# Latent attention: the rotary keys kept in two zero-padded tiles, so that the rotary score products take 128 rows instead of 64

## The chip, the cores and the metric

The kernel runs on one core of a Trainium2 chip. The metric is the device time of one execution in microseconds (us); the kernel before takes 5176.0 us in the median of three runs (5172.26 to 5176.6). Five engines work side by side, each through its own queue: PE (TensorE, the matrix products; its weight loads stand in the profile as PEld), DVE (VectorE), ACT (ScalarE), POOL (GpSimd) and SP (SyncE, which issues the transfers here). They wait for one another by semaphores. A measurement of this kernel can tell two versions apart if their times differ by about 0.2%, some 10 us.

## The reference

The program is a chain of two blocks on 512 tokens of width 1024. The first has a chunked attention, a state space mixer, attention to a memory and a layer of experts. The second has two layers, each with a gated delta rule, latent attention, a state space duality mixer and an MLP. The change is in the latent attention of the second block, which runs twice, once per layer:

```python
def mla_mixer(cq, ckv, k_rope, cos, sin, q_norm_g, w_uq, kv_norm_g, w_ukv):
    q = (rmsnorm(cq, q_norm_g) @ w_uq).reshape(Bsz, S, H, MLA_NOPE + MLA_ROPE)      # H = 8, 128 + 64
    q_nope, q_pe = jnp.split(q, [MLA_NOPE], axis=-1)
    q_pe = apply_rope(q_pe, cos[:, :, None, :], sin[:, :, None, :])
    kv = (rmsnorm(ckv, kv_norm_g) @ w_ukv).reshape(Bsz, S, H, MLA_NOPE + MLA_V)
    k_nope, v = jnp.split(kv, [MLA_NOPE], axis=-1)
    k_pe = apply_rope(k_rope, cos, sin)                                             # one for all heads
    def attend(args):
        qn, qp, blk = args
        sc = (jnp.einsum('bqhd,bkhd->bhqk', qn, k_nope) + jnp.einsum('bqhr,bkr->bhqk', qp, k_pe))
        sc = jnp.where(kpos[None, :] <= qpos[:, None], sc * scale, -jnp.inf)
        return jnp.einsum('bhqk,bkhd->bqhd', jax.nn.softmax(sc, axis=-1), v)
```

A score is thus the sum of two products, one over the 128 channels of a head without position and one over its 64 rotary channels. The rotary key is the same for all eight heads.

## The kernel before, in words

Tokens lie along the free axis and channels along the 128 partitions. The latent attention has three stages, and between two stages all engines meet at a barrier; the wait for it stands at line 60 of the helper that ends a stage.

The first stage, "mla_up", makes the queries, keys and values by products in three passes (L103 to L105 in `product`: high times high, high times low, low times high). It leaves the unturned rotary queries in `rotated` (four tiles, each with two heads: the even head in partitions 0 to 63, the odd one in 64 to 127), and the rotary key in `latents(6)`, which the trace calls `small`. The weights of the layer hold that key's 64 columns twice, so that partitions 64 to 127 of the tile repeat partitions 0 to 63, and each head finds a copy in the partitions of its queries. The eight value tiles lie in `scratch` (0 to 6) and `spare[:, 1, :]` (the eighth).

The second stage, L2552 to L2582, prepares the attention. It turns the five rotary tiles: PE multiplies each by the constant `swap` (L2560), DVE multiplies that by the sine (L2579) and the tile by the cosine (L2580), and adds the two (L2582). Beside it PE transposes the eight value tiles (L2565) and ACT copies them to `vals` (L2572), which the trace calls `mla_v`.

The third stage is `attention` (L956), with 32 jobs: eight heads by four blocks of 128 queries. Job j = 4h + q has q + 1 blocks of keys, so 128, 256, 384 or 512 columns. PE's order is written out by hand. For each job it makes the scores (L1021: first the product over 128 rows, then the rotary one over 64 rows, both 32-bit floats and each issued as two matrix instructions, into one bank), then a quarter of the products of one of the eight gate tiles that are computed beside the attention (`GateBeside.pe`, six products of 512 columns, L103 to L105), then the transposes of the probabilities of job j - 2 (L993), and a part of the product with the values for the head before (L1003). DVE adds the mask (L1054), takes the row maximum (L1057), and divides the probabilities of the job before by their sum (L1039, L1043); ACT takes the exponentials (L1090). Gate tile f takes jobs 4f to 4f + 3. There is one bank for all gate tiles, so DVE must have evicted tile f - 1 (L924, issued on DVE at the beginning of job 4f, that is behind L1043 of job 4f - 2) before PE begins tile f with its L103 of job 4f. The lines of the score products are these, in `scores` (L2584) and in `attention`:

```python
            return [(qT[:, h, qs], k_of(h)[:, ks]), (rotated[r, h // 2, qs], latents(6)[r, ks])]
                    for n, (a, b) in enumerate(pairs):
                        last = nc.tensor.matmul(score_banks[j % 3][:, 0:keys(q) * P], a, b, start=(n == 0), stop=(n == len(pairs) - 1))
```

Here `r` is the half of the partitions that belongs to the head.

Of the kernel before, what the change touches and what calls it, by code (L numbers as in the profile page):

```python
# [14 lines left out]
P = 128  # L15
# [2503 lines left out]
def latent_attention(nc, dram, layer, qT, latents, yT, xn, col, cst, ones, weights, rstd, banks, ident, scratch, tools, spare, cosT, sinT):  # L2519


    with ExitStack() as held:
# [27 lines left out]
        pr = sb("mla_probs", [P, 3, T])  # L2550

        with stage(nc, "mla_swapped mla_turned mla_copied mla_rotated dve_step") as (block, swapped, turned, copied, rotated_one, dve_step):  # L2552
            turning = [latents(6)] + [rotated[:, f, :] for f in range(4)]

            @block.tensor
            def _(pe):
                for n, x in enumerate(turning):
                    if n >= 3:
                        pe.wait_ge(rotated_one, n - 2)
                    nc.tensor.matmul(banks[4 + n % 3], cst("swap"), x, start=True, stop=True).then_inc(swapped, 1)  # L2560
                for c in range(8):
                    if c >= 4:
                        pe.wait_ge(copied, c - 3)
                    for t in range(TT):
                        last = nc.tensor.transpose(banks[c % 4][:, t * P:(t + 1) * P], v_of(c)[:, t * P:(t + 1) * P], ident)  # L2565
                    last.then_inc(turned, 1)

            @block.scalar
            def _(act):
                for c in range(8):  # L2570
                    act.wait_ge(turned, c + 1)
                    nc.scalar.copy(vals[:, :, c * P:(c + 1) * P], tiles4(banks[c % 4])).then_inc(copied, 1)  # L2572

            @block.vector
            def _(dve):
                link = Chain(dve, dve_step)
                for n, x in enumerate(turning):
                    dve.wait_ge(swapped, n + 1)
                    nc.vector.tensor_tensor(pr[:, n % 2, :], banks[4 + n % 3], sinT, ALU.mult).then_inc(rotated_one, 1)  # L2579
                    link(nc.vector.tensor_tensor(x, x, cosT, ALU.mult))  # L2580
                    dve.wait_ge(rotated_one, n + 1)
                    link(nc.vector.tensor_tensor(x, x, pr[:, n % 2, :], ALU.add))  # L2582

        def scores(h, qt):  # L2584
            r = slice(64 * (h % 2), 64 * (h % 2) + 64)
            qs, ks = slice(qt * P, (qt + 1) * P), slice(0, (qt + 1) * P)
            return [(qT[:, h, qs], k_of(h)[:, ks]), (rotated[r, h // 2, qs], latents(6)[r, ks])]
# [526 lines left out]
```

## Time and profile before

| what | value |
|---|---|
| median of three runs | 5176.0 us (5172.26 to 5176.6) |
| the profiled execution, its own time | 5178.97 us |
| its span, from the first to the last instruction | 5177.1 us |
| PE busy | 4973.1 us, 96% of the span |
| PEld busy | 4028.3 us, 78% |
| DVE busy | 2890.4 us, 56% |
| ACT busy | 1804.5 us, 35% |
| POOL busy | 701.9 us, 14% |
| mean granted clock of PE | 0.981 |

The span and the execution's own time differ by 1.9 us, which lie outside the first and last instruction. PE is busy nearly all the time, by modelled ends of its instructions: matrix products overlap in the array, so a busy PE may still be slower than it could be. How fast it really goes is read from the distance between the starts of two neighbouring instructions. The granted clock is given as a share of 2.4 GHz; 0.5 is 1.2 GHz.

### The profile page before, as it was taken

What the parts mean: (1) busy time and instruction counts of PE and PEld (TensorE: products, weight loads), DVE (VectorE), ACT (ScalarE), POOL (GpSimd) and SP (SyncE); (2) the same over time, 40 slices, a digit from 0 to 9 for tenths busy, and PEclk for the clock granted to TensorE, in tenths of its full rate; (3) what the DMA queues carried; (4) which work ended last, traced back from release to release, by engine and by line L of the source; (5) the groups of instructions that cost most, each with busy time, mean ns of one, the idle gap of its engine ahead of it and who ended that gap; (6) DMA issues with size and microseconds to landing.
All of it is one profiled execution on the core that took longest, in us unless ns stands there. A gap on an engine that the chain in (4) does not pass through costs nothing. (4 is left out here: it accounts for less than half of the span.)

```text
span 5177.1 us, 62482 instructions
## 1 busy us (share of the span) xinstructions
PE 4973.1 (96%) x24184; PEld 4028.3 (78%) x24184; DVE 2890.4 (56%) x5294; ACT 1804.5 (35%) x2840; POOL 701.9 (14%) x494
## 2 busy tenths in 40 slices
PE   8879999999999999999999999999989999999999
PEld 6438688888887888878887677888878876777887
DVE  6676568888303444466546555544474465565433
ACT  3314433333322222233333334343333333343422
POOL 4641002222240000001300001000003100011000
PEclk9989999999999999998999999999989999999999
DMA  2012133555545555531022121322210221112222
GB/s 106 25 45 96 47 116 112 186 187 187 181 154 213 195 193 192 193 122 37 1 90 70 53 78 49 106 94 98 90 49 1 76 74 59 65 58 103 93 98 82
DMA packets 231733, 527.60 MB, mean 102 GB/s; under 512 B 19600, under 2 KB 89488, under 8 KB 230032
## 3 DMA queue, kind: packets, MB, share of 16 engines
q1 hardware_dynamic: 231440, 523.61, 29.5%
q8 instruction: 194, 3.18, 0.2%
q14 instruction: 99, 0.81, 0.1%
HBM read 448.03 MB, written 75.50 MB: 101 GB/s over the span
## 5 line engine op out<-in xcount | busy, mean ns | idle before, releaser
L552 DVE TENSOR_TENSOR weight_low<-ring,weight_high 128x1024 fp32r<-128x1024 f32 (+2 forms) x606 | 709.5, 1171 | 1231.9 <-PE banks L105 1166.2
L540 ACT CAST weight_high<-ring 128x1024 fp32r<-128x1024 f32 (+2 forms) x728 | 729.5, 1004 | 547.1 <-PE banks L105 519.1
L103 PE MATMUL banks<-x_high,weight_high 128*128 128x512 f32 x1856 | 751.6, 405 | 26.8 <-DVE weight_low L552 17.1
L552 POOL TENSOR_TENSOR weight_low<-ring,weight_high 128x1024 fp32r<-128x1024 f32 x122 | 298.5, 2448 | 3310.0 <-PE banks L105 2155.6
L105 PE MATMUL banks<-x_high,weight_low 128*128 128x512 f32 x1856 | 728.6, 393 | 0.0
L104 PE MATMUL banks<-x_low,weight_high 128*128 128x512 f32 x1856 | 728.2, 392 | 0.0
L103 PEld LDWEIGHTS banks<-x_high,weight_high 128*128 128x128 f32 x1856 | 351.5, 189 | 139.9 <-issue 44.8
L103 PE MATMUL banks<-xn_high,weight_high 128*128 128x512 f32 x1024 | 410.8, 401 | 0.7 <-ACT hT L1744 0.7
L104 PEld LDWEIGHTS banks<-x_low,weight_high 128*128 128x128 f32 x1856 | 352.0, 190 | 75.8 <-issue 6.7
L105 PEld LDWEIGHTS banks<-x_high,weight_low 128*128 128x128 f32 x1856 | 351.4, 189 | 75.4
L103 PE MATMUL banks<-act_high,weight_high 128*128 128x512 f32 x1024 | 399.5, 390 | 5.6 <-DVE act_low L1976 5.6
L105 PE MATMUL banks<-xn_high,weight_low 128*128 128x512 f32 x1024 | 399.5, 390 | 0.0
L104 PE MATMUL banks<-act_low,weight_high 128*128 128x512 f32 x1024 | 399.1, 390 | 0.0
L105 PE MATMUL banks<-act_high,weight_low 128*128 128x512 f32 x1024 | 399.1, 390 | 0.0
L104 PE MATMUL banks<-xn_low,weight_high 128*128 128x512 f32 x1024 | 398.8, 389 | 0.0
L1947 ACT CAST act_high<-activations 128x512 fp32r<-128x512 f32 x126 | 78.9, 626 | 489.1 <-PE banks L105 485.2
L1855 DVE TENSOR_SCALAR first_hot<-iota,spare,rstd 128x128 f32<-128x128 f32 x512 | 187.9, 367 | 73.3 <-ACT rstd L1769 57.1
L103 PEld LDWEIGHTS banks<-act_high,weight_high 128*128 128x128 f32 x1024 | 192.7, 188 | 46.2 <-issue 6.4
L105 PEld LDWEIGHTS banks<-xn_high,weight_low 128*128 128x128 f32 x1024 | 192.2, 188 | 41.5
L105 PEld LDWEIGHTS banks<-act_high,weight_low 128*128 128x128 f32 x1024 | 192.6, 188 | 40.3
L104 PEld LDWEIGHTS banks<-act_low,weight_high 128*128 128x128 f32 x1024 | 192.8, 188 | 40.0
L103 PEld LDWEIGHTS banks<-xn_high,weight_high 128*128 128x128 f32 x1024 | 192.7, 188 | 36.0 <-ACT hT L1744 0.9
(633 smaller groups left out, 9107.9 us busy)
## 6 DMA issues: line engine op xcount, KB each, us to landing
ring<-in_peer_u SPq DMA_DIRECT2D x128, 512.0 KB, 3.4
ring<-in_peer_v SPq DMA_DIRECT2D x128, 512.0 KB, 3.4
acts<-dot_act SPq DMA_DIRECT2D x128, 256.0 KB, 2.0
gates<-gate_block SPq DMA_DIRECT2D x64, 512.0 KB, 4.6
ring<-in_w_up SPq DMA_DIRECT2D x64, 512.0 KB, 3.2
ring<-in_w_down SPq DMA_DIRECT2D x64, 512.0 KB, 3.2
activations<-acts SPq DMA_DIRECT2D x126, 256.0 KB, 3.7
gates_in<-gates SPq DMA_DIRECT2D x126, 256.0 KB, 3.9
```

The source lines that it names most:

```text
L103: nc.tensor.matmul(out, w_high, x_high, start=start, stop=False)
L104: nc.tensor.matmul(out, w_high, x_low, start=False, stop=False)
L105: return nc.tensor.matmul(out, w_low, x_high, start=False, stop=stop)
L540: self.nc.scalar.copy(self.wH[:, g % HIGHS, 0:kc * P], self.ring[:, g % SLOTS, 0:kc * P]).then_inc(self.high_made, 1)
L552: ops.tensor_tensor(self.wL[:, g % LOWS, 0:kc * P], self.ring[:, g % SLOTS, 0:kc * P], self.wH[:, g % HIGHS, 0:kc * P].bitcast(F32), ALU.s ...
L1855: v.tensor_scalar(hotA[:, m % HOTS, k, :], iota, first[:, n:n + 1], gateT[:, n:n + 1], ALU.is_equal, ALU.mult)
L1947: nc.scalar.copy(aH[:, n % 2, :], weighed_tile(n)).then_inc(act_high, 1)
```

## The change

The rotary key is split into two tiles of 128 partitions. `latents(6)` keeps the turned key in partitions 0 to 63 and gets zeros in 64 to 127; a new tile, `odd_key`, has zeros in 0 to 63 and the turned key in 64 to 127. The rotary product of a head then takes all 128 rows of its query tile, of which the other head's half meets zeros; even heads take `latents(6)`, odd heads `odd_key`. `odd_key` lies in `spare[:, 1, :]`, where the eighth value tile was, so that tile is now transposed first (`order`), and DVE waits for this transpose before it writes there. The sine product of the key goes to a third row of `pr` and its addition is left to the end of the stage, where it is made in two halves of 64 partitions; two memsets write the zeros.

```diff
-        with stage(nc, "mla_swapped mla_turned mla_copied mla_rotated dve_step") as (block, swapped, turned, copied, rotated_one, dve_step):
+        first_sines, odd_key = pr[:, 2, :], spare[:, 1, :]
+
+        with stage(nc, "mla_swapped mla_turned mla_copied mla_rotated dve_step split_step") as (
+                block, swapped, turned, copied, rotated_one, dve_step, split_step):
             turning = [latents(6)] + [rotated[:, f, :] for f in range(4)]
+            order = (7, *range(7))
...
-                for c in range(8):
-                    if c >= 4:
-                        pe.wait_ge(copied, c - 3)
+                for n, c in enumerate(order):
+                    if n >= 4:
+                        pe.wait_ge(copied, n - 3)
                     for t in range(TT):
-                        last = nc.tensor.transpose(banks[c % 4][:, t * P:(t + 1) * P], v_of(c)[:, t * P:(t + 1) * P], ident)
+                        last = nc.tensor.transpose(banks[n % 4][:, t * P:(t + 1) * P], v_of(c)[:, t * P:(t + 1) * P], ident)
                     last.then_inc(turned, 1)
...
-                for c in range(8):
-                    act.wait_ge(turned, c + 1)
-                    nc.scalar.copy(vals[:, :, c * P:(c + 1) * P], tiles4(banks[c % 4])).then_inc(copied, 1)
+                for n, c in enumerate(order):
+                    act.wait_ge(turned, n + 1)
+                    nc.scalar.copy(vals[:, :, c * P:(c + 1) * P], tiles4(banks[n % 4])).then_inc(copied, 1)
...
                     dve.wait_ge(swapped, n + 1)
-                    nc.vector.tensor_tensor(pr[:, n % 2, :], banks[4 + n % 3], sinT, ALU.mult).then_inc(rotated_one, 1)
+                    sines = first_sines if n == 0 else pr[:, n % 2, :]
+                    nc.vector.tensor_tensor(sines, banks[4 + n % 3], sinT, ALU.mult).then_inc(rotated_one, 1)
                     link(nc.vector.tensor_tensor(x, x, cosT, ALU.mult))
                     dve.wait_ge(rotated_one, n + 1)
-                    link(nc.vector.tensor_tensor(x, x, pr[:, n % 2, :], ALU.add))
+                    if n > 0:
+                        link(nc.vector.tensor_tensor(x, x, pr[:, n % 2, :], ALU.add))
+                link = Chain(dve, split_step)
+                x, second = latents(6), slice(64, P)
+                dve.wait_ge(turned, 1)
+                nc.vector.memset(odd_key[0:64, :], 0.0)
+                link(nc.vector.tensor_tensor(odd_key[second, :], x[second, :], first_sines[second, :], ALU.add))
+                nc.vector.tensor_tensor(x[0:64, :], x[0:64, :], first_sines[0:64, :], ALU.add)
+                nc.vector.memset(x[second, :], 0.0)
 
         def scores(h, qt):
-            r = slice(64 * (h % 2), 64 * (h % 2) + 64)
             qs, ks = slice(qt * P, (qt + 1) * P), slice(0, (qt + 1) * P)
-            return [(qT[:, h, qs], k_of(h)[:, ks]), (rotated[r, h // 2, qs], latents(6)[r, ks])]
+            return [(qT[:, h, qs], k_of(h)[:, ks]), (rotated[:, h // 2, qs], (odd_key if h % 2 else latents(6))[:, ks])]
```

The instructions of the attention stage stand in the same order as before; only the rows and the tile of the rotary product differ. In the stage ahead of it, the order on DVE changes. These are DVE's last rows of that stage in the kernel before, from the turning of the last rotary query tile to the barrier (L60) and the first instruction of the attention. The semaphores in brackets bear the names that an earlier stage gave to their numbers.

```order
L2580 TENSOR_TENSOR mla_rotated<-mla_rotated,cosT 128x512
L2582 TENSOR_TENSOR mla_rotated<-mla_rotated,mla_probs 128x512 [waits mix_in_pre0_added,mix_in_pre0_summed]
L60 UNCONDITIONAL_BRANCH [waits mix_in_pre0_summed]
L1033 UNCONDITIONAL_BRANCH [waits barrier_Pool_Activation_PE_DVE_SP_release]
L1054 SCALAR_TENSOR_TENSOR scratch<-banks,consts_sb 128x128 [waits inputs_loaded]
```

And these are DVE's rows in the same place now.

```order
L2584 TENSOR_TENSOR mla_rotated<-mla_rotated,cosT 128x512
L2587 TENSOR_TENSOR mla_rotated<-mla_rotated,mla_probs 128x512 [waits mix_in_pre0_added,mix_in_pre0_summed]
L2591 MEMSET spare 64x512 [waits made,mix_in_pre0_summed]
L2592 TENSOR_TENSOR spare<-small,mla_probs 64x512
L2593 TENSOR_TENSOR small<-small,mla_probs 64x512 [waits mix_in_pre0_rooted]
L2594 MEMSET small 64x512
L60 UNCONDITIONAL_BRANCH
L1033 UNCONDITIONAL_BRANCH [waits barrier_Pool_Activation_PE_DVE_SP_release]
```

Four instructions on 64 partitions stand between the last addition of the queries and the barrier, and the addition of the key on 128 partitions, which was the third instruction of the stage, is gone from its head.

On PE in the same stage, before, from the five products with `swap` to the transposes of the value tiles (`scratch` and, last, `spare`):

```order
L2560 MATMUL banks<-small,consts_sb 128x512
L2560 MATMUL banks<-mla_rotated,consts_sb 128x512 x2
L2560 MATMUL banks<-mla_rotated,consts_sb 128x512 [waits mix_in_pre0_added] x2
L2565 MATMUL banks<-ident,scratch 128x128 x16
L2565 MATMUL banks<-ident,scratch 128x128 [waits ident_made]
```

And now:

```order
L2563 MATMUL banks<-small,consts_sb 128x512
L2563 MATMUL banks<-mla_rotated,consts_sb 128x512 x2
L2563 MATMUL banks<-mla_rotated,consts_sb 128x512 [waits mix_in_pre0_added] x2
L2568 MATMUL banks<-ident,spare 128x128 x4
L2568 MATMUL banks<-ident,scratch 128x128 x12
```

The eighth value tile (`spare`) is transposed first, and the others move back by one place.

## Rows read from the trace of the kernel before

**Rows 1.** Busy time and clock in the two attention stages (layer 0, layer 1):

```profile
core 0: us, PE busy (x) PEld busy (x) DVE busy (x) ACT busy (x) POOL busy (x), PEclk, DMA share, GB/s
2879.60:3003.20 123.60, 123.13 (x560) 83.13 (x560) 59.22 (x143) 43.55 (x112) 0.00 (x0) 0.96 0.10 35
4323.60:4445.60 122.00, 121.66 (x560) 82.13 (x560) 59.24 (x143) 43.48 (x111) 0.00 (x0) 0.97 0.10 35
```

**Rows 2.** What PE waited for in the first attention stage:

```profile
engine line waited for: us in total, times, longest us
PE banks L1021 <- PEq L60: 3.3, 1, 3.3
PE banks L103 <- DVE gdn_v L924: 0.3, 1, 0.3
```

**Rows 3.** PE in time order, jobs 23 to 25: start, us, engine, line:

```profile
2964.57 1.02 PE L1021 MATMUL banks<-mla_c,gdn_v 128*128 128x512 f32 x2
2965.52 1.12 PE L1021 MATMUL banks<-small,mla_rotated 64*128 64x512 f32 x2
2966.57 0.50 PE L103 MATMUL banks<-x_high,weight_high 128*128 128x512 f32 x1
2966.91 0.40 PE L104 MATMUL banks<-x_low,weight_high 128*128 128x512 f32 x1
2967.14 0.40 PE L105 MATMUL banks<-x_high,weight_low 128*128 128x512 f32 x1
...
2968.73 0.39 PE L1021 MATMUL banks<-hT,gdn_v 128*128 128x128 f32 x2
...
2969.46 0.50 PE L103 MATMUL banks<-x_high,weight_high 128*128 128x512 f32 x1
2969.80 0.40 PE L104 MATMUL banks<-x_low,weight_high 128*128 128x512 f32 x1
...
2971.95 0.60 PE L1021 MATMUL banks<-hT,gdn_v 128*128 128x256 f32 x2
...
2973.44 0.39 PE L104 MATMUL banks<-x_low,weight_high 128*128 128x512 f32 x1
```

**Rows 4.** PE's weight loads ahead of the two score products of job 23:

```profile
2964.46 0.30 PEld L1021 LDWEIGHTS banks<-mla_c,gdn_v 128*128 128x128 f32 x2
...
2965.52 0.29 PEld L1021 LDWEIGHTS banks<-small,mla_rotated 64*128 64x128 f32 x2 [0.76 <-issue]
```

**Rows 5.** PE in the memory attention, where every product has 128 rows:

```profile
563.02 1.03 PE L1021 MATMUL banks<-qkT,mqT 128*128 128x256 f32 x4
563.88 0.38 PE L993 MATMUL banks<-ident,scratch 128*128 128x128 f32 x2
564.10 1.02 PE L1009 MATMUL banks<-turned_probs,mv 128*128 128x512 f32 x2
564.96 1.03 PE L1021 MATMUL banks<-qkT,mqT 128*128 128x256 f32 x4
```

**Rows 6.** DVE between jobs 23 and 24 of the first attention stage:

```profile
2966.68 0.69 DVE L1054 SCALAR_TENSOR_TENSOR scratch<-banks,consts_sb 128x512 f32<-128x512 f32 x1 [2.22 <-PE banks L1021]
...
2968.53 0.68 DVE L924 TENSOR_TENSOR gdn_v<-banks,rstd 128x512 f32<-128x512 f32 x1
```

**Rows 7.** The second layer's first eviction of a gate tile, DVE:

```profile
4338.62 0.69 DVE L924 TENSOR_TENSOR gdn_v<-banks,rstd 128x512 f32<-128x512 f32 x1
```

**Rows 8.** The product that waits for it, PE:

```profile
4339.45 0.47 PE L103 MATMUL banks<-x_high,weight_high 128*128 128x512 f32 x1 [0.28 <-DVE gdn_v L924]
```

**Rows 9.** DVE in the preparing stage of layer 0:

```profile
2868.93 0.69 DVE L2579 TENSOR_TENSOR mla_probs<-banks,sinT 128x512 f32<-128x512 f32 x1 [3.55 <-PE banks L2560]
2869.54 0.68 DVE L2580 TENSOR_TENSOR small<-small,cosT 128x512 f32<-128x512 f32 x1
2870.25 0.69 DVE L2582 TENSOR_TENSOR small<-small,mla_probs 128x512 f32<-128x512 f32 x1
2870.98 0.69 DVE L2579 TENSOR_TENSOR mla_probs<-banks,sinT 128x512 f32<-128x512 f32 x1
...
2878.45 0.69 DVE L2582 TENSOR_TENSOR mla_rotated<-mla_rotated,mla_probs 128x512 f32<-128x512 f32 x1
```

**Rows 10.** The zero memset of line 2263: duration ns min/median/max, starts, form:

```profile
L2263 DVE MEMSET cum<- x2: 485/485/485, 2306.8 to 3752.3; 128x512 f32 x2
```

**Rows 11.** The copy of line 2273, on 64 partitions, same columns:

```profile
L2273 DVE COPY small<-scratch x2: 423/424/425, 2319.7 to 3765.3; 64x512 f32<-64x512 f32 x2
```

## The prediction, as it was put on record before the run

> **What bounds the kernel now.** I read the table of stages first. In both attention stages PE is busy 123.13 of 123.60 us and 121.66 of 122.00 us, while DVE is busy 59 us and ACT 44 us [rows 1]: the reader is to see that PE alone sets the length of these stages. The table of waits agrees. Once the first stage has begun, PE waits for another engine a single time, 0.3 us, before L103; its other entry is the 3.3 us until the barrier opens at the start [rows 2]. So anything that PE does faster inside the stage is a gain, up to the point where one of its waits comes back.
>
> Busy time hides how fast PE goes, so next I read distances between starts. Without a change of rows the memory attention gives the pace [rows 5]: four instructions of 256 columns take 563.88 - 563.02 = 0.86 us, 0.215 each; two of 128 columns 0.22 us, 0.11 each; two of 512 columns 0.86 us, 0.43 each. The gate products follow at 2967.14 - 2966.91 = 0.23 us [rows 3]. Each job has two score products of two instructions each. At that pace a job of 512 columns would need 4 x 0.43 = 1.72 us from its first score product to L103, and 0.23 more to L104: 1.95 us. It takes 2966.91 - 2964.57 = 2.34 us, 0.39 more. A job of 128 columns should take 4 x 0.11 + 0.23 = 0.67 us and takes 2969.80 - 2968.73 = 1.07 us, 0.40 more; one of 256 columns should take 4 x 0.215 + 0.23 = 1.09 us and takes 2973.44 - 2971.95 = 1.49 us, 0.40 more [rows 3]. The excess does not grow with the columns, so it is a price per change and not per element.
>
> In the job of 512 columns it splits thus: 0.95 us from the first product to the rotary one against 0.86 (0.09 over), 1.05 us from there to L103 against 0.86 (0.19 over), and 0.34 us from L103 to L104 against 0.23 (0.11 over) [rows 3]. The weight loads show why [rows 4]: the load of the 128-row product starts at 2964.46, 0.11 us ahead of its product, under the one before; the load of the 64-row product starts at 2965.52, with its product, after 0.76 us in which the loader stood idle. So about 0.22 us is two weight loads that stand bare, and about 0.18 us is the array running empty ahead of each.
>
> One rule of the Trainium skill names this: the page TensorEngine Tiling (Array Packing), section Key Properties, says that a change of the tiling mode drains the engine. The trace agrees, with 0.09 and 0.08 us beyond the loads; no other number here depends on it.
>
> **The change part by part.** *The rotary products on 128 rows.* Same instructions, same columns, no change of rows on either side. I take the whole excess as removed: 64 jobs (32 in each layer) x 0.40 = 25.6 us. The few jobs at 1.2 GHz would give somewhat more; I leave that out.
>
> A rule that speaks against this stands in the page TensorE: Matmul & The Clock Gate, section Part 3 (packing small matmuls): a weight load overlaps a running product only when its row group differs. By it the wider load would still stand bare and only the 0.18 us would go, 64 x 0.18 = 11.5 us instead of 25.6. Rows 4 speak against it, where a load on all rows runs under a product on all rows; I give that outcome a place among the rivals.
>
> *The eviction of the gate tile, a wait that comes back.* PE may begin gate tile f only when DVE has evicted tile f - 1. Let 0 be the start of job 23, at 2964.57. DVE's chain starts with the mask of job 23 at 2.11 [rows 6], 0.04 after the modelled end of the rotary pair (0.95 + 1.12 = 2.07, rows 3), and runs without a gap through the maximum, the reciprocal and the division to L924, which ends at 2968.53 + 0.68, that is 4.64. In the new kernel the rotary pair would start at 0.86 and last as long as its 128-row neighbour, 1.02, so it ends at 1.88: DVE gains only 0.19 us and L924 ends at 4.45. In the second layer L103 starts 0.14 us after L924's end (4339.45 against 4338.62 + 0.69) [rows 7, 8], so L103 of job 24 can start at 4.59. PE itself would be there at 1.95 + 1.82 + 0.44 = 4.21 (the 1.82 is 2968.73 - 2966.91, which stays). So it waits 0.38 us, say 0.4, at each of 7 tile boundaries in each layer: 14 x 0.4 = 5.6 us given back. The first boundary of a layer waits 0.3 us already; I price its growth like the others. Below, this term can be nothing, if DVE's chain shortens as much as PE's; above, I allow twice the sum. Behind L103 on PE stand only its own gate products; the transposes of job 22 come after them and their input was divided before the eviction began, so nothing else is held up.
>
> *The split key.* DVE ends the preparing stage: its last addition starts at 2878.45 [rows 9], and PE then waits for the barrier [rows 2]. Removed from DVE's queue: one linked addition, 2870.98 - 2870.25 = 0.73 us. Added at the end: one linked addition on 64 partitions, one unlinked (at the pace of 2869.54 - 2868.93 = 0.61), and two memsets. The trace has no addition on 64 partitions. The copy on 64 partitions with 512 columns takes 0.42 us [rows 11], the addition on 128 partitions 0.69 [rows 9]; I take the latter's price, as it is the same operation. A memset of 128 x 512 takes 0.485 us [rows 10]; half of that would be the lower end for 64 partitions, and I take the full price. So 0.73 + 0.61 + 2 x 0.49 - 0.73 = 1.6 us per layer; with the lower ends 0.42 + 0.42 + 0.24 + 0.24 - 0.73 = 0.6 us. All of it lies on the path, since PE has no work before the barrier: 3.2 us for both layers, 1.2 at the least. The new wait for the first transposes costs nothing: these are over long before DVE gets there, as only the swaps stand ahead of them.
>
> *The new order of the transposes* is the same work for PE and ACT, and both end ahead of DVE: nothing.
>
> *The clock.* PE's idle time ahead of the attention grows from 3.3 to 4.9 us. The granted clock of 0.96 and 0.97 [rows 1] stands for 0.04 x 123.6 x 2 = 9.9 us and 0.03 x 122.0 x 2 = 7.3 us at 1.2 GHz. How these stretches move I can't tell from one execution; I put zero, with 3 us to either side over the two layers and what follows.
>
> **The sum.** 25.6 - 5.6 - 3.2 = 16.8 us. The profiled execution took 5178.97 us (span 5177.1 and 1.9 outside it), which would become 5162.2. It lies 3.0 us above the median of 5176.0, so against the median the forecast is 5159.2, say 5159 us.
>
> **The rivals.**
> *A. The eviction holds up nothing.* For it: PE waited there once in 32 jobs [rows 2]. Against it: the chain from mask to eviction has no slack and starts from the same product. Price: the 5.6 us stay, 5153.6 us. Chance 0.15.
> *B. The wider loads stand bare.* Then 11.5 us are saved and 3.2 paid; PE being slower, the eviction takes back about nothing: 5176.0 - 8.3 = 5167.7 us. Rows 4 and the even pace of rows 5 speak against it. Chance 0.10.
> *C. The rows are not the cause,* but that the second product has other tiles or adds into the same bank. Then only the key's price is left: 5179.2 us, no change that can be told. In rows 5 the tiles change without a gap, which speaks against it. Chance 0.06.
> *D. Slower: the longer idle time holds the clock down.* The place is the start of the attention in each layer, where PE now stands still for 4.9 us. Each us at 1.2 GHz costs half a us of work. To be slower by over 0.2% (10.4 us) it has to eat 16.8 + 10.4 = 27.2 us, so 54 us more at 1.2 GHz, 27 per layer on top of today's 9.9 and 7.3. With 30 more in each layer the time would be 5176.0 - 16.8 + 30 = 5189 us. PE is without a gap once it has started, and now gets back to full clock within 10 us [rows 1]; a small chance, 0.05.
>
> **How the numbers follow.** The forecast has 0.64; its own range is 5153 to 5166. The whole range reaches from A with 2 us of clock, 5152, to the forecast with twice the eviction's price and 3 us of clock, 5159.2 + 5.6 + 3 = 5168, which takes in B; I say 5169. Faster by over 0.2%, about what a measurement of this kernel can tell from no change, means below 5165.6. The forecast gives 0.60 of its 0.64 to that, A all its 0.15, B 0.02: 0.77. Within 0.2%: 0.04 of the forecast, 0.08 of B and all 0.06 of C: 0.18. Slower: D, 0.05.
>
> **What would show it.** In the new profile, job 23 should take 1.95 us from its first score product to L104, with all score loads at 128 rows and started ahead of their products. The table of waits should show L103 waiting for L924 some 14 times, 0.3 to 0.8 us each; if it shows one or none, A holds. The stages should last some 10 us less each. PE's wait for the barrier ahead of them should be near 4.9 us; DVE's last four rows there show the prices of the 64-partition operations. Rotary loads that still start with their products would make the forecast wrong (B), and so would a granted clock below 0.9 in the stage (D).

## The result, and the profile after

The changed kernel takes 5151.24 us (median of 6 runs, 5149.14 to 5156.43) beside 5176.3 us for the kernel before (6 runs): a ratio of 0.9953, with a 95% interval of 0.9943 to 0.9962. That is 25.1 us less. The forecast was 16.8 us less, 5159 us, and its range began at 5152: the direction was right, the gain half as large again, and the time falls just below the range. The profiled execution took 5149.14 us, with a span of 5147.2 us.

The table of stages, now over the attention of each layer from its first product to the last mix; the row's columns are those of [rows 1]:

```profile
2879.40:2992.00 112.60, 110.02 (x560) 85.59 (x560) 59.01 (x143) 43.80 (x112) 0.00 (x0) 0.98 0.11 38
4305.80:4419.00 113.20, 110.16 (x560) 85.73 (x560) 58.97 (x143) 44.24 (x113) 0.00 (x0) 0.98 0.11 38
```

The same 560 instructions of PE take about 11 us less in the first layer than in [rows 1]. PE in time order, job 23 and the head of job 24, as in [rows 3]:

```profile
2955.39 1.02 PE L1021 MATMUL banks<-mla_c,gdn_v 128*128 128x512 f32 x2
2956.26 1.02 PE L1021 MATMUL banks<-spare,mla_rotated 128*128 128x512 f32 x2
2956.71 0.80 PE L103 MATMUL banks<-x_high,weight_high 128*128 128x512 f32 x1
2957.35 0.40 PE L104 MATMUL banks<-x_low,weight_high 128*128 128x512 f32 x1
...
2960.00 0.47 PE L103 MATMUL banks<-x_high,weight_high 128*128 128x512 f32 x1 [0.22 <-DVE gdn_v L924]
```

From the first score product to L104 the job takes 2957.35 - 2955.39 = 1.96 us, where it took 2.34. The last row is L103 of job 24, and it waits for the eviction. The weight loads of job 23, as in [rows 4]:

```profile
2955.28 0.30 PEld L1021 LDWEIGHTS banks<-mla_c,gdn_v 128*128 128x128 f32 x2
2955.83 0.19 PEld L1021 LDWEIGHTS banks<-spare,mla_rotated 128*128 128x128 f32 x1 [0.24 <-issue]
```

The first load of the rotary product now runs at 2955.83, 0.43 us ahead of its product. The table of waits of the first attention stage, as in [rows 2]:

```profile
PE banks L1021 <- PEq L60: 5.6, 1, 5.6
PE banks L103 <- DVE gdn_v L924: 2.0, 7, 0.7
```

PE waits for the eviction at each of the 7 tile boundaries, where it waited once, and 5.6 us for the barrier, where it waited 3.3. The wait for the barrier was foreseen at 4.9 us; PE also ends its transposes 0.5 us sooner behind the first product with `swap` (8.0 us instead of 8.5). DVE's end of the preparing stage, with the form of each operation:

```profile
2876.63 0.48 DVE L2591 MEMSET spare<- 64x512 f32 x1 [0.16 <-DVE mla_rotated L2587]
2877.13 0.69 DVE L2592 TENSOR_TENSOR spare<-small,mla_probs 64x512 f32<-64x512 f32 x1
2877.85 0.68 DVE L2593 TENSOR_TENSOR small<-small,mla_probs 64x512 f32<-64x512 f32 x1
2878.68 0.48 DVE L2594 MEMSET small<- 64x512 f32 x1
```

Both kinds cost on 64 partitions what they cost on 128 [rows 9, 10]: 0.48 us a memset, 0.69 an addition.

The lengths of the parts, from the starts of four instructions in each trace: the first product with `swap`, the first score product, the first product of the output (which follows an idle time of 4.6 us), and the end of the span. "Between" runs from there to layer 1's first `swap`, "rest" from layer 1's first output product to the span's end. All in us.

| trace | preparation 0 | attention 0 | between | preparation 1 | attention 1 | rest |
|---|---|---|---|---|---|---|
| before | 11.90 | 128.02 | 1304.03 | 11.90 | 126.56 | 726.90 |
| after | 13.63 | 116.62 | 1296.15 | 13.64 | 116.78 | 724.54 |

The four edited stages hold 11.40 + 9.78 - 1.73 - 1.74 = 17.7 us of the gain, near the 16.8 of the sum. The rest of the 29.9 us between these two spans lies where nothing was edited: 7.9 us between the layers, 2.4 us in the rest, and 2.0 us ahead of the first preparation (2867.79 us before, 2865.84 after), where the change can't have acted.

Part of the 17.7 us is the granted clock. These are stretches around the start of the first attention, at 2879.69 us in the kernel before:

```profile
2877.34:2879.34 2.00, 0.00 (x0) 0.00 (x0) 1.77 (x3) 0.00 (x1) 0.00 (x0) 1.00 0.00 0
2879.70:2889.50 9.80, 9.80 (x22) 6.42 (x22) 1.78 (x6) 2.33 (x5) 0.00 (x0) 0.50 0.30 107
```

And at 2879.47 us in the changed kernel:

```profile
2877.45:2879.47 2.02, 0.00 (x1) 0.03 (x1) 1.53 (x3) 0.04 (x1) 0.00 (x0) 0.50 0.00 0
2879.47:2884.28 4.81, 4.81 (x13) 3.98 (x14) 0.58 (x2) 1.74 (x3) 0.00 (x0) 0.50 0.59 218
2884.28:2891.47 7.19, 7.19 (x28) 4.92 (x27) 3.57 (x10) 1.46 (x5) 0.00 (x0) 1.00 0.00 0
```

The figure ahead of the last two is PE's granted clock. In the kernel before it is still 1.00 in PE's idle time and 0.50 for the first 9.8 us of the attention. In the changed kernel, where PE stands idle for longer, it has fallen to 0.50 while PE still waits, and is back at 1.00 after 4.8 us of the attention: two of the microseconds at 1.2 GHz lie where PE has no work, and cost nothing.

### The profile page after: what moved, and what is told of

The parts are those of the page before. It is cut to its first block and busy times, and to the rows that moved or that the text cites. A ratio compares the mean times of both kernels' runs of the same rounds, so it can differ in the third digit from the quotient of the medians.

```text
span 5147.2 us, 62486 instructions
## 1 busy us (share of the span) xinstructions
PE 4939.9 (96%) x24184; PEld 4029.3 (78%) x24184; DVE 2903.8 (56%) x5300; ACT 1800.2 (35%) x2840; POOL 704.3 (14%) x494
## 3 DMA queue, kind: packets, MB, share of 16 engines
q1 hardware_dynamic: 231440, 523.61, 29.9%
## 5 line engine op out<-in xcount | busy, mean ns | idle before, releaser
L103 PE MATMUL banks<-x_high,weight_high 128*128 128x512 f32 x1856 | 758.7, 409 | 30.2 <-DVE weight_low L552 17.1
L104 PE MATMUL banks<-x_low,weight_high 128*128 128x512 f32 x1856 | 727.0, 392 | 0.0
L103 PEld LDWEIGHTS banks<-x_high,weight_high 128*128 128x128 f32 x1856 | 351.3, 189 | 123.1 <-issue 26.8
L104 PEld LDWEIGHTS banks<-x_low,weight_high 128*128 128x128 f32 x1856 | 351.3, 189 | 82.0 <-issue 10.6
L103 PE MATMUL banks<-xn_high,weight_high 128*128 128x512 f32 x1024 | 410.5, 401 | 0.7 <-ACT hT L1744 0.7
L103 PE MATMUL banks<-act_high,weight_high 128*128 128x512 f32 x1024 | 399.0, 390 | 5.6 <-DVE act_low L1976 5.6
L104 PE MATMUL banks<-act_low,weight_high 128*128 128x512 f32 x1024 | 399.0, 390 | 0.0
L104 PE MATMUL banks<-xn_low,weight_high 128*128 128x512 f32 x1024 | 398.9, 390 | 0.0
L103 PEld LDWEIGHTS banks<-act_high,weight_high 128*128 128x128 f32 x1024 | 192.6, 188 | 46.4 <-issue 6.4
L104 PEld LDWEIGHTS banks<-act_low,weight_high 128*128 128x128 f32 x1024 | 192.5, 188 | 40.1
L103 PEld LDWEIGHTS banks<-xn_high,weight_high 128*128 128x128 f32 x1024 | 192.8, 188 | 36.3 <-ACT hT L1744 0.9
```

The lines of the kernel that those rows point to most:

```text
L103: nc.tensor.matmul(out, w_high, x_high, start=start, stop=False)
L104: nc.tensor.matmul(out, w_high, x_low, start=False, stop=False)
```

## The experiments

**The kernel before, once more.** No edit. It asks whether the part outside the stages is chance.

> The kernel before, unchanged, for a second trace and a clock for each run. Of the 29.8 us between the two profiled executions, the two attention stages and the stages ahead of them hold 17.7 us (11.4 and 9.8 us less in the attention, 1.7 us more in each preparation); 12.1 us lie elsewhere, mostly where a stretch at 1.2 GHz is shorter or missing. Theory 1 (where such stretches fall elsewhere is chance and differs from run to run): this trace shows the stretches elsewhere in other places and lengths than the first one, their sum moving by several us, and the median over many runs is within 3 us of 5176. Theory 2 (they belong to the program): the same stretches as in the first trace, among them the one of some 10 us at 3183 us and the one at 3866 us.

Measured: 5179.87 us beside 5180.8, ratio 0.9998 (0.9989 to 1.0007). The stages are 11.89, 128.26, 11.89 and 128.15 us, the part between them 1303.80, and the rest 729.61 us instead of 726.90. Its second attention is 1.6 us longer than in the first trace; against this trace the edited stages of the changed kernel gain 280.2 - 260.7 = 19.5 us and not 17.7.

**The changed kernel, twice more.** No edit.

> The changed kernel, unchanged, timed in 5 rounds beside the one before. Theory 1: the gain over many runs comes down from 25 us towards the 17.7 us of the stages, to 17 to 21 us (ratio 0.9960 to 0.9967), and the trace has other stretches at 1.2 GHz than the first. Theory 2: the gain stays at 24 to 27 us (0.9948 to 0.9954), and the stretch at about 3183 us is missing again.

Measured: 5159.47 us beside 5180.8, ratio 0.9959 (0.9945 to 0.9972).

> The changed kernel once more, on the chip of the two others. If what lies outside the stages is chance, the gain against the kernel before is 17 to 22 us, and the trace has the attention at 116.5 to 117 us and the preparation at 13.63 us again, with stretches at 1.2 GHz elsewhere that differ from the first trace. If 25 us is what the change is worth, it comes out at 24 to 27 us.

Measured: 5150.95 us beside 5178.43, ratio 0.9953 (0.9940 to 0.9966). The three measurements agree within their intervals; by the medians the change is worth 25.1, 21.3 and 27.5 us. All three traces have preparations of 13.63 to 13.64 us and attentions of 116.5 to 116.8 us. The part between the layers does differ: 1296.15 and 1296.49 us in the first and third, 1302.86 in the second. One place where it differs is a stretch of some 10 us in the duality stage of layer 0. First the kernel before, then the changed kernel in its first and its second trace; PE's granted clock is again the figure ahead of the DMA share and GB/s, here 0.52, 1.00 and 0.53:

```profile
3183.60:3193.80 10.20, 10.20 (x36) 7.50 (x36) 2.90 (x5) 5.33 (x18) 3.98 (x4) 0.52 0.01 2
```

```profile
3171.00:3181.20 10.20, 9.82 (x56) 6.61 (x55) 4.96 (x7) 8.18 (x26) 5.83 (x5) 1.00 0.01 2
```

```profile
3175.00:3185.20 10.20, 10.20 (x36) 7.31 (x36) 3.11 (x5) 5.10 (x17) 3.78 (x4) 0.53 0.01 2
```

The same program at the same place goes at 1.2 GHz in one execution, with 36 products, and at 2.4 GHz in another, with 56. So neither theory held in full: the stretches do move between executions of one kernel, but the gain did not come down to the 17.7 us of the stages.

The clock of every execution says how much of this is chance. The kernel before has a mean granted clock of 0.9803 over 87 executions (0.979 to 0.983), the changed kernel 0.9823 over 16 (0.980 to 0.984). The shares of the clock that were not granted, 0.0197 x 5176 = 102 us and 0.0177 x 5151 = 91 us, differ by 11 us. This is an estimate, since a low clock in idle time costs nothing, but it is a difference between the kernels and not between two single executions.

**The split alone.** The rotary products take 64 rows of the two tiles:

```diff
+            r = slice(64 * (h % 2), 64 * (h % 2) + 64)
             qs, ks = slice(qt * P, (qt + 1) * P), slice(0, (qt + 1) * P)
-            return [(qT[:, h, qs], k_of(h)[:, ks]), (rotated[:, h // 2, qs], (odd_key if h % 2 else latents(6))[:, ks])]
+            return [(qT[:, h, qs], k_of(h)[:, ks]), (rotated[r, h // 2, qs], (odd_key if h % 2 else latents(6))[r, ks])]
```

> The key is split into two tiles as in the changed kernel, but the rotary products still take 64 rows. If the 64-row products are the whole gain and the preparation the whole loss, the preparation takes 1.7 us more in each layer and each job of 512 columns still 2.34 us from its first score product to L104: 5176 + 3.5 = 5179.5 us, 3 to 5 us slower. If the two tiles themselves (other addresses, no repeated key) have a part in the gain, the attention stages are shorter than 128 us and the time is below the kernel before. If the longer idle time ahead of the attention moves the stretches at 1.2 GHz for the better all through the rest, it is 3 to 8 us faster.

Measured: 5179.76 us beside 5180.8, ratio 1.0002 (0.9993 to 1.0011). The preparations take 13.63 us as in the changed kernel, the attentions 125.76 and 128.23 us as before. Job 23 shows the price of the change of rows again:

```profile
2963.43 1.02 PE L1021 MATMUL banks<-mla_c,gdn_v 128*128 128x512 f32 x2
2964.39 1.12 PE L1021 MATMUL banks<-spare,mla_rotated 64*128 64x512 f32 x2
2965.44 0.53 PE L103 MATMUL banks<-x_high,weight_high 128*128 128x512 f32 x1
2965.80 0.40 PE L104 MATMUL banks<-x_low,weight_high 128*128 128x512 f32 x1
```

It is 2965.80 - 2963.43 = 2.37 us with the new tiles and the old rows, against 1.96 with the new rows. So rows are the cause, not tiles or banks. Beyond them the attention gains by the clock: with the old rows the first attention is 2.3 us shorter than before, at a clock of 0.80 over its first 12 us instead of 0.59, and the second is not (0.57). The 3.5 us that the preparations lose can't be told from nothing in the total.

**The eviction earlier.** In the changed kernel, DVE evicts gate tile f at the end of job 4f + 3, ahead of L1039 and L1043 of the job before:

```diff
-        if f and quarter == 0:
-            self.evict(dve, f - 1)
...
+    def dve_mid(self, dve, j):
+        f, quarter = divmod(j, 4)
+        if quarter == 3 and f < DC - 1:
+            self.evict(dve, f)
...
+                if beside:
+                    beside.dve_mid(dve, j)
                 if j:
                     normalize(j - 1)
```

> The changed kernel with one more change: DVE evicts gate tile f at the end of job 4f + 3, ahead of the reciprocal and the division of the job before, and not after them. If the chain from mask to eviction is what L103 waits for, the waits before L103 (7 in the first attention stage, 2.0 us in sum) go to 0 to 0.3 us and the kernel gains 3 to 5 us against the changed one. If the division that is moved back by 0.7 us holds up the transposes instead, L993 shows waits on DVE and nothing is gained.

Measured: 5149.97 us beside 5180.8, ratio 0.9939 (0.9925 to 0.9952), 9.5 us below the changed kernel in the same rounds, with intervals that overlap. The attentions take 113.72 and 112.79 us, 2.7 and 4.0 us less than in the changed kernel's trace of these rounds. The waits of its first attention stage (the new lines move L1021 to L1024):

```profile
PE banks L1024 <- PEq L60: 5.6, 1, 5.6
PE banks L103 <- DVE gdn_v L924: 0.2, 1, 0.2
```

The seven waits are one. The same edit in the kernel before:

> The kernel before, with the earlier eviction alone. If the wait for the eviction is made by the faster rotary products, as the prediction had it, there is little to gain here: the one wait of 0.3 us in each layer goes, 0 to 1.5 us, no change that can be told. If the eviction was on the path all along, the attention stages are 2 us or more shorter, and 4 to 7 us are gained.

Measured: 5176.47 us beside 5177.16, ratio 0.9997 (0.9988 to 1.0005); attentions of 124.98 and 126.57 us, where the table of stages puts the clock at 0.99 and 0.97. No gain can be told there: the wait is made by the faster rotary products, as the prediction had it.

**Keeping PE busy ahead of the attention.** In the changed kernel, behind the transposes of the preparing stage:

```diff
+                for _ in range(40):
+                    nc.tensor.matmul(banks[7][:, 0:P], ones, ones, start=True, stop=True)
```

> The changed kernel, with 40 products of 128 columns of ones behind the transposes on PE in each preparing stage (4.8 us at the 0.12 us of line 527), in the 5.6 us in which PE otherwise waits for DVE's split of the key. If that idle time is why the attention begins at 1.2 GHz, the first gate products of the stage stand 0.23 us apart and not 0.43, the stage falls from 116.6 to 113 us, and the kernel is 6 to 8 us faster than the changed one, near 5147 us beside 5156. If other work sets the clock, the stage stays at 116 to 117 us. If DVE's path to the barrier is held up by them, the preparation grows beyond 13.6 us.

Measured: 5161.56 us beside 5177.16, ratio 0.9970 (0.9958 to 0.9982): above the changed kernel by its ratio, with intervals that overlap, and by 2.4 us in the edited stages. My count was wrong: a product of 32-bit floats is two instructions, and the 18 at line 527 are nine products. PE in time order:

```profile
2875.74 9.10 PE L2571 MATMUL banks<-ones 128*128 128x128 f32 x80
2885.14 0.46 PE L1021 MATMUL banks<-mla_c,gdn_v 128*128 128x128 f32 x2 [0.30 <-PEq L60]
...
2885.58 0.48 PE L103 MATMUL banks<-x_high,weight_high 128*128 128x512 f32 x1
2885.89 0.39 PE L104 MATMUL banks<-x_low,weight_high 128*128 128x512 f32 x1
```

The 80 instructions take 9.10 us and hold the barrier up: the preparation takes 17.25 us. But the attention begins at full clock and lasts 114.3 us in both layers instead of 116.6 to 116.8, so the idle time is why it began at 1.2 GHz, and that cost 2.4 us in each layer. The three versions with such products further down agree: their six attentions are at a clock of 1.00 too.

**The split on POOL.** The two memsets and two additions move to POOL, beside DVE's turning:

```diff
-                link = Chain(dve, split_step)
...
+                link = Chain(pool, split_step)
...
-                nc.vector.memset(odd_key[0:64, :], 0.0)
-                link(nc.vector.tensor_tensor(odd_key[second, :], x[second, :], first_sines[second, :], ALU.add))
...
+                nc.gpsimd.memset(odd_key[0:64, :], 0.0)
+                pool.wait_ge(rotated_one, 1)
+                pool.wait_ge(dve_step, 1)
+                link(nc.gpsimd.tensor_tensor(odd_key[second, :], x[second, :], first_sines[second, :], ALU.add))
```

> The changed kernel, with the four instructions that split the key (two memsets, two additions on 64 partitions) on POOL, beside DVE's turning of the queries. If their price of 3.5 us is a matter of their place at DVE's end alone, the preparation falls from 13.63 us to 11.2 us, 0.7 below the kernel before (one addition less on DVE), and the kernel gains 4 to 6 us, the shorter idle time included. If POOL and DVE slow each other, DVE's additions take more than 0.69 us and the gain is below 3 us.

Measured: 5155.47 us beside 5177.16, ratio 0.9962 (0.9949 to 0.9975), the same as the changed kernel. The preparation takes 12.49 us, not 11.2. While POOL makes its two additions, two of DVE's instructions are longer:

```profile
2870.46 1.32 POOL L2597 TENSOR_TENSOR spare<-small,mla_probs 64x512 f32<-64x512 f32 x1
2871.86 1.60 POOL L2598 TENSOR_TENSOR small<-small,mla_probs 64x512 f32<-64x512 f32 x1
...
2870.68 1.65 DVE L2587 TENSOR_TENSOR mla_rotated<-mla_rotated,mla_probs 128x512 f32<-128x512 f32 x1
...
2872.97 1.04 DVE L2584 TENSOR_TENSOR mla_rotated<-mla_rotated,cosT 128x512 f32<-128x512 f32 x1
```

1.65 for 0.69 and 1.04 for 0.68 give back 1.3 us of the 2.4 expected.

**The three together,** with 20 products of ones and then with 17:

> The changed kernel with the earlier eviction, the split on POOL and 20 products of ones ahead of the barrier. If the three prices are separate, their gains add up: 7 us for the eviction, 5 for the split, 5 to 7 for the clock, so 5138 to 5142 us beside 5156 for the changed kernel, ratio to the kernel before 0.992. If the idle time left ahead of the attention (some 3 us without the products) no longer brings the clock down, the products add nothing and the sum is 12 us.

Measured: 5143.32 us beside 5177.16, ratio 0.9936 (0.9923 to 0.9948); preparation 12.79 us, attention 111.07 us in both layers. The prices of the eviction and of the clock add up in the attention (116.6 - 3.2 - 2.4 = 111.0 us). The total stays 1 us above the 5138 to 5142 that were expected, as the preparation fell by 0.8 us in each layer and not by 2.4.

> As all three changes together, with 17 products of ones and not 20: a product of 32-bit floats is two instructions, of 0.115 us each here, so 20 took 4.63 us and held the barrier up. 17 take 3.9 us and should end with DVE's last addition: preparation 12.5 us (12.79 with 20), attention 111.1 us at full clock as before. 0.6 us less in all, which no timing can tell: 5142 to 5145 us beside a kernel before of 5177 to 5180. If the products have to reach up to the barrier to keep the clock, the attention is longer than 112 us.

Measured: 5144.98 us beside 5178.43, ratio 0.9935 (0.9923 to 0.9946); preparations 12.50 and 13.81 us, the second at a clock of 0.88, and attentions 111.11 and 111.08. And the eviction with 22 products, the split left on DVE:

> The earlier eviction and 22 products of ones (44 x 0.115 = 5.1 us), the split left at DVE's end as in the changed kernel: preparation 13.63 us and attention 111.1 us, so 12 us below the changed kernel by the stages, and 2.3 us above all three together. If POOL's split costs more than its 1.1 us in each layer show (it made two of DVE's instructions longer), this one is as fast as all three.

Measured: 5142.06 us beside 5178.43, ratio 0.9934 (0.9921 to 0.9947); preparation 13.63 us, attention 111.15 and 111.07 us. Its table of stages:

```profile
2882.00:2988.70 106.70, 106.33 (x560) 83.39 (x560) 59.14 (x143) 43.46 (x112) 0.00 (x0) 1.00 0.12 40
4304.90:4411.60 106.70, 106.25 (x560) 83.38 (x560) 59.12 (x143) 43.51 (x112) 0.00 (x0) 1.00 0.12 40
```

PE is busy in all but 0.4 us of each stage, at a clock of 1.00. All three versions lie below the changed kernel by their ratios against the same kernel before, and by 11 to 13 us in their edited stages; among them no order can be told, and the last needs neither POOL nor a further wait.

**Pure delays.** In the kernel before and in the changed one, products that nobody reads are put into job 8 of each attention stage, 5 or 10 of them:

```diff
                     if beside:
                         beside.pe(pe, j)
+                    if beside and j == 8:
+                        for _ in range(5):
+                            nc.tensor.matmul(banks[5][:, 0:P], ident, ident, start=True, stop=True)
```

> The kernel before, with 5 idle products of 128 columns (10 instructions of 0.115 us, 1.15 us) in job 8 of each attention stage: pure delay where PE is the bound, with no other edit. If the part of the 25 us that lies outside the edited stages hangs on when a stage ends, the stretches of 1.2 GHz behind the attention move by another amount than the delay: from the first product behind the second attention to the end this kernel no longer takes the 722.7 us of the second trace of before but another value between 718 and 723, and the total changes by other than 2.3 us. If they do not hang on it, 722.7 us stays and the total is 2.3 us above the kernel before.

Measured: 5174.83 us beside 5178.27, ratio 0.9988 (0.9979 to 0.9997). With 2.3 us more work this kernel is 3.4 us faster than the one before by the medians. The mean granted clock of its 11 executions is 0.9823 (0.981 to 0.984), that of the 26 of the kernel before in the same rounds 0.9802 (0.979 to 0.982).

> The same with 10 products, 2.3 us in each stage. If it hangs on when a stage ends, the rest again takes another value, and the total is not 4.6 us above the kernel before; a kernel that does this much more work may then be as fast as before. If not, 722.7 us for the rest and 5182 to 5184 us in all.

Measured: 5176.28 us beside 5178.27, ratio 0.9998 (0.9989 to 1.0007), with 4.6 us more work; clock 0.9823 (11 executions, 0.981 to 0.984).

> The changed kernel with the same 5 idle products in job 8 of each stage. In its three traces it took 718.2 us behind the second attention. If that hangs on when the stage ends, the value moves towards 722.7 us and the total grows by more than the 2.3 us of the products; if it belongs to the change, 718.2 us stays and the total is 2.3 us above the changed kernel.

Measured: 5155.51 us beside 5178.27, ratio 0.9954 (0.9940 to 0.9967), where the changed kernel has 0.9953 to 0.9959. The rest stays at 724.4 us, as the second side had it; whether the total grew by 2.3 us, by more or by nothing can't be told. (The 722.7 and 718.2 us of the expectations count from a point 6 to 7 us further on; from the first output product it is 729.61 and 724.5 us.)

> The changed kernel with 10 idle products in job 8 of each stage, 4.6 us in all. If it hangs on when the stage ends, the rest is not the 718.2 us of the changed kernel, or the first part behind the first attention (1296 or 1303 us) takes another value; if it belongs to the change, both stay and the total is 4.6 us more.

Measured: 5164.07 us beside 5178.27, ratio 0.9970 (0.9961 to 0.9979): some 6 to 9 us above the changed kernel for 4.6 us of work, which the intervals can't tell from 4.6. Its clock is 0.9809 over 10 executions (0.979 to 0.982), below the changed kernel's 0.9823. The rows of the rest, from layer 1's first output product to the end of the span, for the kernel before in its two traces, before with 5 and with 10 products, the changed kernel, and the changed kernel with 10 (one fence each):

```profile
4450.20:5177.10 726.90, 710.80 (x3238) 581.16 (x3238) 363.14 (x440) 253.34 (x373) 38.59 (x27) 0.99 0.25 87
```

```profile
4455.89:5185.50 729.61, 713.28 (x3238) 582.80 (x3238) 363.06 (x440) 252.75 (x373) 38.50 (x27) 0.98 0.26 87
```

```profile
4448.68:5173.10 724.42, 708.08 (x3238) 578.98 (x3238) 363.12 (x440) 252.69 (x373) 38.54 (x27) 0.99 0.26 87
```

```profile
4446.22:5173.00 726.78, 710.82 (x3238) 581.28 (x3238) 363.11 (x440) 252.72 (x373) 38.54 (x27) 0.99 0.26 87
```

```profile
4422.66:5147.20 724.54, 708.43 (x3238) 579.37 (x3238) 363.14 (x440) 252.67 (x373) 38.52 (x27) 0.99 0.26 87
```

```profile
4432.34:5161.90 729.56, 713.53 (x3238) 583.16 (x3238) 363.04 (x440) 252.72 (x373) 38.25 (x27) 0.98 0.26 87
```

It is the same 3238 products each time. They take 724.4, 726.8 or 729.6 us, in kernels with the change and without it; DVE's busy time is the same to 0.1 us, and the difference is in PE's. The kernel before, with a mere delay, has the changed kernel's 724.4, and the changed one 729.6, so the values do not belong to the change. That the delay chose them these rows do not show: each is one execution, and the kernel before has 726.90 and 729.61 without any. What shows an effect of the delay is the clock over all executions, which 5 or 10 products raised from 0.9802 to 0.9823 in the kernel before. The place is again the duality stage. Fifteen us of it, from 174.8 us behind the first output product, in the kernel before (second trace), and the same kernel with 5 products:

```profile
4630.70:4645.70 15.00, 15.00 (x58) 10.12 (x58) 4.92 (x7) 8.75 (x27) 5.73 (x5) 0.66 0.01 2
```

```profile
4623.50:4638.50 15.00, 14.62 (x88) 10.21 (x88) 7.81 (x11) 10.94 (x34) 8.36 (x7) 1.00 0.00 1
```

At a clock of 0.66 PE makes 58 products in 15 us, at 1.00 it makes 88.

## Why the prediction was wrong, point by point

**PE is the bound of the attention: right.** Nothing but PE's own work and pace, its clock included, and the waits that it has for DVE changed the stage's length in any run.

**The rotary products, 25.6 us: right in kind, 1.6 us too large.** A job of 512 columns takes 1.96 us (1.95 foreseen). At full clock the stage takes 111.1 us without waits for the eviction. The kernel before takes 128.02 us at a clock of 0.96 [rows 1], some 0.04 x 123.6 = 4.9 us of which are the clock, so 123.1 us at full clock; with the earlier eviction it is no shorter. That makes 12.0 us for each stage, 24 in all, 0.38 us for a job.

The Trainium skill (TensorE: Matmul & The Clock Gate, Part 3) says that a weight load overlaps a running product only when its row group differs. The trace does not agree, and the measurement decides: the load at 2955.83 is for all 128 rows and lies under a product on all 128 rows. The Trainium skill (TensorEngine Tiling (Array Packing), Key Properties) also says that a change of the tiling mode drains the engine. The split alone agrees so far as the old rows with the new tiles kept the price of 0.4 us.

**The eviction, 5.6 us: right, 0.8 us too small.** L103 of job 24 starts 2960.00 - 2955.39 = 4.61 us behind job 23's first score product; 4.59 was foreseen. Between stages at full clock, with and without the earlier eviction, the price is 114.3 - 111.1 = 3.2 us in each layer, 6.4 in all. The table of waits shows only 2.0 us a layer, since it counts from the modelled end of the pair ahead (0.39 us long, but 0.22 from start to start).

**The split, 3.2 us: right.** 13.63 - 11.90 = 1.73 us in each layer, 3.5 in all. That is 0.3 us more than the sum had. The choice of the full price for 64 partitions was right.

**The clock, "I put zero, with 3 us to either side over the two layers and what follows": the step that failed.** The three terms above come to 24.0 - 6.4 - 3.5 = 14.1 us, where the sum had 16.8. The medians differ by 25.1, so the term that was put at nothing holds about 11 us. The clock of all executions gives the same 11 us by its own estimate (102 less 91).

In the stages it gave 3.1 us. Over the first 12 us of each attention the clock is 0.59 and 0.73 in the first trace of the kernel before and 0.80 and 0.78 in that of the changed one, so 4.9 + 3.2 us are lost to it before and 2.4 + 2.6 after. With 14.1 this makes 17.2 us, where the traces have 17.7 for the four stages. The second trace of the kernel before loses 5.2 + 5.0 us, and the other two of the changed one 4.9 and 5.0 in both layers together. That the stages came out near the 16.8 of the sum is thus luck: three terms were 2.7 us too favourable together, and the clock made up for it.

Outside the stages, where nothing was edited, lies the rest: 25.1 - 17.7 = 7.4 us in the medians, or 25.1 - 19.5 = 5.6 with the stages of the second trace before, and 12 in the pair of profiled executions, of which 2.0 lie ahead of everything that was edited. I had treated it as a small error around the sum. It is a term of its own, larger than the eviction, and its middle need not be zero: with the work of the pure delays taken off, the kernel before moved by -3.4 - 2.3 = -5.7 us and by -2.0 - 4.6 = -6.6 us. The intervals leave at least 3.9 and 1.0 us of that.

A page of the Trainium skill has a reason why two executions of one program differ (TensorE: Matmul & The Clock Gate, Part 1): the chip judges PE's activity on a time base that runs on by itself and is not restarted by the kernel. The traces agree so far as one kernel meets the same stage at either clock. Why a delay and the change shift the mean over many executions, the runs do not show.

**The rivals.** A (no wait for the eviction) fell with the seven waits, though its 5153.6 us lay nearer to the result than the forecast: that it came close is luck. B and C fell with the loads and with the split alone. D had the mechanism, idle time that brings the clock down, for 2.4 us a layer, and its sign wrong: the longer idle time ahead of the attention lost less to the clock than the shorter one, as it took in the beginning of the stretch at 1.2 GHz.

What stays open: which of a stage's stretches go at 1.2 GHz, and by what rule. The runs show that a pure delay moves the mean clock, up in the kernel before and, with 10 products, down in the changed one; a rule that would have given 7 us ahead of the run they do not show. Nor is it settled why the stretch at the attention's start is longer in some executions than in others: the split alone, with the longer idle time too, lost no more than the changed kernel in its first attention and as much as the kernel before in its second (125.76 and 128.23 us).

## What to carry to other kernels

A lone product on 64 rows among products on 128 cost about 0.4 us on PE here, at 128, 256 and 512 columns alike, with its weight load and the next one standing bare; where the other rows can meet zeros, padding was cheaper, and the padding should be made once, off the path. When an engine gets faster inside a stage, look for the chain that starts from the same product and ends in a wait of that engine; here moving one eviction ahead of a division was worth 6 us more. Where a forecast is some tens of us in a long kernel, the stretches at 1.2 GHz, in the stages that nobody edited too, need a range of their own and not 3 us: two traces of the kernel before, unchanged, differ by 5185.5 - 5177.1 = 8.4 us, and what the change moved in all was about 11.

## What the runs showed of the hardware that had not been expected

- More work made the kernel faster, if by little: 2.3 us of products that nobody reads, 5174.83 against 5178.27 us (ratio 0.9979 to 0.9997), with the mean granted clock at 0.9823 instead of 0.9802.
- A longer idle time ahead of a stage did not cost more: the clock fell 2.0 us ahead of the first attention in the changed kernel and was back at 1.00 after 4.8 us of it, where the kernel before went at 0.50 for 9.8 us.
- DVE's additions and memsets take on 64 partitions what they take on 128 (0.69 and 0.48 us), though its copy on 64 takes 0.42 us [rows 11].
- Two additions on POOL made DVE's instructions beside them 1.65 and 1.04 us long instead of 0.69.
- Products of ones in place of the idle time ahead of the attention brought its granted clock from 0.98 to 1.00 and its length from 116.7 to 114.3 us (a row of 80 instructions, 9.1 us); with the earlier eviction, 44 were enough for a clock of 1.00, at 111.1 us.
